# Attention scores in three banks, router results in the mixer's bank, queries loaded two steps ahead, and picks ahead of the residual's root

## The chip, the cores and the metric

The kernel runs on one core of a Trainium2 chip, in one launch. A core has TensorE for matrix products (PE in the profile, with its weight loads as PEld), VectorE (DVE), ScalarE (ACT), GpSimd (POOL), and SyncE (SP), which here only issues transfers. Products go to PSUM, which has eight banks of 512 float32 in each of 128 partitions. The metric is the device time of one execution in microseconds, lower is better.

## The reference

One layer of a hybrid diffusion backbone over 2048 latent tokens of width 1024, in float32, with 256 context tokens. Cut to what matters here:

```
h   = modulate(rms_norm(x), shift1, scale1);  proj = h @ w_in
att = attention of 8 heads over a window of +-128 tokens, all context keys and one sink logit per head
hy  = gated long convolution of the other half of the channels
x   = x + g1 * (concat(rms_norm(att), rms_norm(hy)) @ w_out)
h2  = modulate(rms_norm(x), shift2, scale2)
logits = h2 @ router          # 4 groups and 32 experts: the best group, in it the two best experts
x   = x + g2 * sum over the two experts of gate * (silu(h2 @ w1) * (h2 @ w3)) @ w2
```

An attention tile is 128 queries against 640 keys: 256 of the context, and 384 of the window, called local here. Queries and keys have 64 channels a head. The 8 heads share 2 key heads.

## The kernel before, in words

The program has six stages. The change lies in the fifth (`stage5`, from line 1641) and in the few loads for it at the end of the stage before. The fifth takes 16 tiles of 128 tokens through attention, the output projection (the mixer), the residual, the router and the placing of each token's record in its expert's list. The sixth stage runs the experts from those lists.

`pipeline` (line 1633) runs steps -1 to 18 for each engine, written out without a loop. In step t an engine works on five tiles at once: scores of tile t+1, values of t, projection of t-1 (`project`), residual and router of t-2 (`route`), and placing of t-3 (`place`). The order within a step is written by hand for every engine, and engines meet by semaphores only. So each engine does its list in order, and a wait at one place holds all behind it.

TensorE's list (`step` from line 1920) goes by heads. `head(p)` first transposes pieces of tile t's exponentials (groups of four 128x128 transposes, ten groups, numbered c0 to c9 by `turns`, line 1766) and then multiplies queries and keys of head p of tile t+1: a context product of 256 columns (line 1943) and a local product of 384 (line 1945). They use two halves of the array's rows, and each is two passes in the trace, since the data are float32. Score bank pair `S` has two banks, the context's part in the first and the local part in the second, and every head writes there once VectorE has read the head before (semaphore `sm`). Only for tiles 0 and 1 do odd heads use the mixer's pair `M` instead (`score_banks`, line 1768).

Between heads stand the other tiles' products: after head 3 eight transposes of the normalised residual (line 1981) into `M` and the whole first half of the value product, 20 products (`tile_values(0)`, line 1957); after head 4 the prefix products over the picks (lines 1989, 1990) into bank `R`; after head 6 the eight transposes of the normalised mixer row (line 1999) into `M`; after head 7 the router's 16 products (line 2007) into `R`, and the second half of the value product. The step ends with two times 24 products of the projection (lines 1971 to 1973, in float32r parts high and low) with four transposes of the values between them (line 1965).

VectorE's `head(p)` adds the mask and takes the maximum in one instruction over 640 columns (line 2128) and makes the exponential's bias (line 2132). Among the heads it normalises the residual (line 2186, after head 2), modulates half of its transpose (line 2193, after head 4; ScalarE does the other half, line 2080), copies the prefix (line 2208), and makes the mixer's low part (line 2214, before head 7); after head 7 it adds the router's bias (line 2220) and picks group and experts in some 20 small instructions. ScalarE copies each transposed group from `PT` (line 2035), does the exponentials (line 2041), squares (lines 2065, 2102, 2103), and the mixer's high part (line 2088). The normalised mixer row is a tile of its own, `mixn` (lines 2249, 2250).

GpSimd does, in order: the root of the residual's variance (lines 1847, 1839), the picks as rows of zeros and ones (lines 1856 to 1864), gate weights, slots and two indirect stores (line 1902), then the root of the mixer's variances (lines 1910, 1839). SP's list loads, a step ahead, the queries of a tile (line 1791) and its hyena rows (line 1797), the residual's input (line 1800), and stores two rows (lines 1807, 1809).

Of the kernel before, what the change touches and what calls it, by code (L numbers as in the profile page):

```python
# [27 lines left out]
ALU = mybir.AluOpType  # L28
ACT = mybir.ActivationFunctionType
AX = mybir.AxisListType  # L30
# [1155 lines left out]
def stage4(e, g):  # L1186
# [24 lines left out]
    with e.stage(clear=True) as st:  # L1211
# [50 lines left out]
        def _(sp):  # L1262
# [55 lines left out]
            sp.dma_start(g.mask[:, :, :], i["mask"].rearrange("p (a k) -> p a k", a=3)).then_inc(ld_att, 16)  # L1318
# [4 lines left out]
            sp.wait_ge(ld_att, 16 * 5)  # L1323
# [317 lines left out]
def stage5(e, g):  # L1641
# [3 lines left out]
    with e.stage(clear=False) as st:  # L1645
# [3 lines left out]
        woh = e.sb(st, "woh", [P, KT, D], F32R)  # L1649
        rw = e.sb(st, "rw", [P, KT, NG + NE])  # L1650
        rb = e.sb(st, "rb", [P, NG + NE])
        g1 = e.sb(st, "g1row", [P, D])
        mask, sink = g.mask, g.sink
        e.sb(st, "mask_room", [P, 3, KEYS])
        e.sb(st, "sink_room", [P, NH])
        e.sb(st, "qb0_room", [2 * HD, NH, P])
# [19 lines left out]
        mixn = e.sb(st, "mixn", [P, 2, HW])  # L1676
# [18 lines left out]
        S = e.ps(st, "S", [P, 2 * 512])  # L1695
# [3 lines left out]
        R = e.ps(st, "R", [P, 512])  # L1699
# [68 lines left out]
        def score_banks(tile, p):  # L1768
            if tile.n < 2 and p % 2:
                return M[:, :, :].rearrange("p a b -> p (a b)")  # L1770
            return S

        @block.sync
        def _(sp):
            def step(t, scores, values, project, route, place):
                if t.n == NT:
# [5 lines left out]
                    for q in range(4):  # L1782
                        sp.dma_start(quarters[q * (P // 4):(q + 1) * (P // 4), :],
                                     g.gate_dram[D + q * (D // 4):D + (q + 1) * (D // 4)].partition_broadcast(P // 4)).then_inc(ld_lead, 16)
                if scores:
                    b = t.back(-1)
                    wait(sp, qk, 8 * (b.n - 1))
                    for part in (slice(0, HD), slice(HD, 2 * HD)):
                        nq = max(b.n, 1)
                        if b.n != 1:  # L1790
                            sp.dma_start(qb[nq % 2][part, :, :], g.q_dram[nq:nq + 1].rearrange("a d h t -> (a d) h t"))\
                              .then_inc(ld_q[nq % 2], 16)
                    wait(sp, mxn, b.n - 1)
                    if isinstance(b.n, int) and b.n == 0:
                        sp.dma_start(wo[:, KT // 2:, :], i["w_out"][0, D // 2:].rearrange("(k p) n -> p k n", p=P)).then_inc(ld_wo, 16)
                        sp.wait_ge(g.last_gated, 16)
                    sp.dma_start(mix[b.par][:, 1, :], g.hyo_dram[bass.ds(b.n * P, P), :]).then_inc(ld_h[b.par], 16)
# [6 lines left out]
                if route:  # L1804
# [4 lines left out]
                    sp.dma_start(g.xn_dram[bass.ds(b.n * P, P), :], xn[b.par][:, :]).then_inc(st_x[b.par], 16)  # L1809
                if t.n == NT + 1:  # L1810
# [11 lines left out]
        def _(pool):  # L1822
# [18 lines left out]
            def step(t, scores, values, project, route, place):  # L1841
                if route:

                    b = t.back(2)
                    pool.wait_ge(sq2, b.n + 1)
                    pool.sem_inc(passed_p, 1)
                    do(pool.tensor_scalar(n2[:, 2:3], n2[:, 3:4], 1.0 / D, EPS, ALU.mult, ALU.add))
                    rsqrt(n2[:, 0:1], n2[:, 2:3], 1).then_inc(n2d, 1)
                if place:

                    pl = t.back(3)
                    b = pl.par
# [11 lines left out]
                    pool.tensor_tensor(pick[:, b, 2, :], pick[:, b, 0, :], pick[:, b, 1, :], ALU.add).then_inc(picked, 1)  # L1864
                    def weights():
# [51 lines left out]
        def _(pe):  # L1917
            pe.wait_ge(setup, 6)

            def step(t, scores, values, project, route, place):  # L1920
                nx, pj, ro, pl = t.back(-1), t.back(1), t.back(2), t.back(3)

                def head(p):
                    if values:
                        for c in turns[p]:
# [9 lines left out]
                            ins.then_inc(tp, 1)  # L1935
                    if scores:
                        if p == 0 and nx.n:
                            pe.wait_ge(ld_q[nx.par], 32 * (nx.half + nx.par))
                        wait(pe, sm, 8 * nx.n + p - (1 if nx.n < 2 and p >= 1 else 0))
                        h = order[p]  # L1940
                        kv = h // 4
                        to = score_banks(nx, p)
                        pe.matmul(to[:, 512 - C:512], qb[nx.par][HD:2 * HD, h, :], g.kT[HD:2 * HD, kv, 0:C],  # L1943
                                  start=True, stop=True)
                        pe.matmul(to[:, 512:512 + 3 * P], qb[nx.par][0:HD, h, :],  # L1945
                                  g.kT[0:HD, kv, bass.ds(nx.n * P, 3 * P)], start=True, stop=True).then_inc(qk, 1)

                def tile_values(half):
# [3 lines left out]
                    for a in range(5):  # L1952
                        for kv in range(2):
                            v = g.v[:, a, kv * HD:(kv + 1) * HD] if a < 2 else \
                                g.v[:, t.n + a, kv * HD:(kv + 1) * HD]
# [3 lines left out]
                    ins.then_inc(pv, 1)  # L1959
# [16 lines left out]
                for p in range(4):  # L1976
                    head(p)
                if route:
# [5 lines left out]
                if values:  # L1984
                    tile_values(0)
                head(4)
                if place:
                    pe.wait_ge(picked, pl.n + 1)
                    pe.matmul(R[:, 64:64 + NE], upper[:, :], pick[:, pl.par, 2, :], start=True, stop=True)
                    pe.matmul(R[:, 128:128 + NE], ones[:, :].broadcast_to([P, P]), pick[:, pl.par, 2, :], start=True, stop=True).then_inc(px, 1)  # L1990
                for p in range(5, 7):
                    head(p)
# [829 lines left out]
```

## Time and profile before

| | |
|---|---|
| time, median of 3 runs | 2490.44 us (2489.55 to 2493.69) |
| the profiled execution | 2492.07 us, its span 2490.3 us |
| mean granted clock of TensorE | 0.962 |
| busy: TensorE, its weight loads | 2247.0 us (90%), 1536.1 us |
| busy: VectorE, ScalarE, GpSimd | 1339.8 us (54%), 1148.0 us (46%), 516.3 us (21%) |
| scores of the fifth stage, first and last start | 1003.0 us and 1524.6 us |

Rows of the timeline give start, duration, engine, line, operation, what is written and read, and the shape; "x8" merges eight in a row; in brackets stand the engine's idle time just before and what ended it. Starts count from the span's start. TensorE's rows overlap, as products are pipelined.

### The profile page before, as it was taken

The page shows a single profiled execution, that of the slowest core. Times are in us where ns is not written, and L with a number is a line of the kernel's source. Part 1 is how long each engine was busy: PE and PEld are TensorE (multiplying, and loading weights), DVE is VectorE, ACT ScalarE, POOL GpSimd, SP SyncE. Part 2 cuts the span into 40 slices and gives each one's busy share as a digit, 9 for nine tenths or more (in the row PEclk, how much of TensorE's full clock was granted, in tenths as well). Part 3 has the DMA queues.
Part 4 walks back from the last instruction along what each step waited for, and adds up shares of the span by engine and source line. Part 5 has one row for each costly group of instructions (what it writes and reads, how often), then busy time and mean ns, then how long its engine had stood idle before and what let it go on. Part 6 is the DMA issues. An engine that isn't in the chain of part 4 may idle for free. (4 is left out here: it accounts for less than half of the span.)

```text
span 2490.3 us, 42842 instructions
## 1 busy us (share of the span) xinstructions
PE 2247.0 (90%) x15061; PEld 1536.1 (62%) x15062; DVE 1339.8 (54%) x2309; ACT 1148.0 (46%) x2065; POOL 516.3 (21%) x842
## 2 busy tenths in 40 slices
PE   5998999999989998799999999669899999899997
PEld 2336777888756675366666666546566666555665
DVE  4456785232345554545555554357556766455764
ACT  4567222122234443645545554146456656455663
POOL 2671110000011010002212222321222122222221
PEclk8999999999989998899999999779999999999999
DMA  8893223222473633421222121559888997777994
GB/s 301 284 277 106 57 54 93 60 68 67 105 194 88 152 76 110 127 59 57 77 77 60 57 77 56 203 176 313 284 266 284 315 336 254 246 231 248 309 308 135
DMA packets 241312, 413.61 MB, mean 166 GB/s; under 512 B 25555, under 2 KB 128859, under 8 KB 236115
## 3 DMA queue, kind: packets, MB, share of 16 engines
q1 hardware_dynamic: 197248, 353.84, 43.5%
q0 software_dynamic: 18800, 44.71, 7.5%
q10 hardware_dynamic: 25125, 13.18, 1.9%
q8 instruction: 90, 1.47, 0.3%
q14 instruction: 49, 0.40, 0.1%
HBM read 344.44 MB, written 76.85 MB: 169 GB/s over the span
## 5 line engine op out<-in xcount | busy, mean ns | idle before, releaser
L937 PE MATMUL ps_proj<-sb_hTh,sb_winh 128*128 128x512 f32 x576 | 234.0, 406 | 5.3 <-DVE sb_hTl L1089 2.6
L2693 PE MATMUL ps_byp<-sb_w,sb_gT 128*128 128x512 f32 x512 | 234.3, 600 | 2.6 <-ACT sb_gT L2500 2.6
L939 PE MATMUL ps_proj<-sb_hTh,sb_winl 128*128 128x512 f32 x576 | 225.0, 391 | 0.0
L938 PE MATMUL ps_proj<-sb_hTl,sb_winh 128*128 128x512 f32 x576 | 224.7, 390 | 0.0
L2128 DVE CUSTOM_DVE_ANT_0 sb_lead<-ps_S,sb_mask 128x640 f32<-128x640 f32 x120 | 98.7, 822 | 115.6 <-PE ps_S L1945 115.6
L2693 PEld LDWEIGHTS ps_byp<-sb_w,sb_gT 128*128 128x128 f32 x512 | 92.5, 191 | 96.9 <-issue 92.3
L2041 ACT ACTIVATE sb_lead<-sb_lead,sb_nm 128x640 f32<-128x640 f32 x128 | 106.3, 830 | 82.5 <-DVE sb_nm L2132 81.9
L2035 ACT COPY sb_lead<-ps_PT 128x512 f32<-128x512 f32 x160 | 89.2, 580 | 87.4 <-PE ps_PT L1933 87.4
L1062 ACT COPY sb_rope_or_conv<-ps_proj 128x512 f32<-128x512 f32 x48 | 28.3, 589 | 219.1 <-PE ps_proj L939 144.9
L937 PEld LDWEIGHTS ps_proj<-sb_hTh,sb_winh 128*128 128x128 f32 x576 | 108.6, 189 | 33.5 <-issue 4.1
L938 PEld LDWEIGHTS ps_proj<-sb_hTl,sb_winh 128*128 128x128 f32 x576 | 108.7, 189 | 25.6 <-issue 4.1
L939 PEld LDWEIGHTS ps_proj<-sb_hTh,sb_winl 128*128 128x128 f32 x576 | 108.4, 188 | 23.2
L2407 DVE TENSOR_TENSOR sb_w1l<-sb_raw,sb_w1h 128x1024 fp32r<-128x1024 f32 x64 | 74.1, 1220 | 88.5 <-ACT sb_w1h L2470 88.5
L1943 PE MATMUL ps_S<-sb_kT,sb_qb 64*128 64x256 f32 x240 | 85.1, 435 | 40.4 <-DVE sb_mx L2128 34.4
L2407 DVE TENSOR_TENSOR sb_w1l<-sb_lead,sb_w1h 128x1024 fp32r<-128x1024 f32 x64 | 74.0, 1219 | 86.3 <-ACT sb_w1h L2470 86.3
L2682 PE MATMUL ps_bh<-sb_w1h,sb_bxh 128*128 128x512 f32 x256 | 110.6, 432 | 8.0 <-DVE sb_bxl L2421 8.0
L1563 DVE TENSOR_TENSOR sb_ab<-sb_ab,ps_gp 128x1024 f32<-128x1024 f32 x64 | 75.3, 1218 | 72.9 <-PE ps_gp L1370 72.9
L1945 PE MATMUL ps_S<-sb_kT,sb_qb 64*128 64x384 f32 x240 | 111.1, 544 | 0.0
L2502 ACT ACTIVATE sb_sg<-ps_bh 128x512 f32<-128x512 f32 x32 | 19.1, 598 | 190.8 <-PE ps_bh L2682 190.8
L1971 PE MATMUL ps_M<-sb_woh,sb_mixh 128*128 128x512 f32 x256 | 104.4, 408 | 0.0
L1145 DVE TENSOR_SCALAR sb_rope_or_conv<-sb_rope_or_conv,sb_cols 128x2048 f32<-128x2048 f32 x11 | 14.8, 1346 | 163.8 <-ACT sb_rope_or_conv L1062 163.8
L2682 PE MATMUL ps_bh<-sb_w1l,sb_bxh 128*128 128x512 f32 x256 | 102.5, 400 | 0.0
(335 smaller groups left out, 5424.6 us busy)
## 6 DMA issues: line engine op xcount, KB each, us to landing
sb_lead<-in_exp_w SPq DMA_DIRECT2D x32, 2048.0 KB, 13.5
sb_w<-in_exp_w SPq DMA_DIRECT2D x32, 2048.0 KB, 9.8
sb_raw<-in_exp_w SPq DMA_DIRECT2D x32, 2048.0 KB, 14.8
sb_ada<-in_ada_w SPq DMA_DIRECT2D x16, 1536.0 KB, 7.6
scr_filt<-sb_fout SPq DMA_DIRECT2D x128, 128.0 KB, 3.4
sb_yh<-scr_filt SPq DMA_DIRECT2D x64, 256.0 KB, 5.0
scr_hy_in<-sb_hcT ACTq DMA_DIRECT2D x12, 1024.0 KB, 5.5
sb_win<-in_w_in SPq DMA_DIRECT2D x9, 1024.0 KB, 6.0
```

Source lines behind the costliest of these rows:

```text
L937: pe.matmul(mp[:, r % 4, 0:N], a, high[:, k, :], start=(k == 0), stop=False)
L938: pe.matmul(mp[:, r % 4, 0:N], a, low[:, k, :], start=False, stop=False)
L939: ins = pe.matmul(mp[:, r % 4, 0:N], b, high[:, k, :], start=False, stop=(k == KT - 1))
L1943: pe.matmul(to[:, 512 - C:512], qb[nx.par][HD:2 * HD, h, :], g.kT[HD:2 * HD, kv, 0:C], start=True, stop=True)
L1945: pe.matmul(to[:, 512:512 + 3 * P], qb[nx.par][0:HD, h, :], g.kT[0:HD, kv, bass.ds(nx.n * P, 3 * P)], start=True, stop=True).then_inc(qk, 1)
L1971: pe.matmul(M[:, half, :], mixh[:, k, :], woh[:, k, cs], start=(k == 0), stop=False)
L2035: act.copy(pt[:, 4 * c:4 * c + 4, :].rearrange("p a t -> p (a t)"), PT[:, (t.par + c) % 2, :])\
L2041: act.activation(pr[:, p, :], pr[:, p, :], ACT.Exp, bias=nm[:, nx.par, p:p + 1], scale=SCALE, accum_out=rsum[:, nx.par, p:p + 1]).then_inc ...
L2128: ve.tensor_tensor_reduce(out=pr[:, p, :], in0=score_banks(nx, p)[:, 512 - C:512 + 3 * P], in1=mask[:, edge, :], scale=1.0, scalar=-3e38, ...
L2407: ve.tensor_tensor(piece(low[m], part), piece(raw13[par][:, m], part), piece(high[m], part).bitcast(F32), ALU.subtract).then_inc(lo[m], 1)
L2682: ins = pe.matmul(hp[:, m, :], a[:, k, :], b[m][:, k, :], start=(k == 0 and j == 0), stop=(k == KT - 1 and j == 2))
L2693: ins = pe.matmul(yp[:, part, :], gT[:, f, :], w2[par][:, f, part * 512:(part + 1) * 512], start=(f == 0), stop=(f == FT - 1), skip_group_ ...
```

## The change

- `S` has three banks. Even heads have their local scores at the end of the first bank, odd heads at the start of the third, and both their contexts in the second. So the local product of head p+1 is issued right behind the context product of head p (`local` in `products`), and only the context product waits for VectorE. For even heads the 640 columns are now local first and context second; the mask has 256 more zero columns for that, and `tile_values` takes the value rows in the matching order. The first head's local product of a tile is issued at the end of the step before. Tile 0 alone still uses `M` for odd heads.
- Bank `R` is gone: prefix and router products go to the first 128 columns of `M`'s second bank. New waits keep them apart: the prefix waits for the residual (`res`), the residual's transposes for the prefix copy (`pxr`), the mixer's transposes for the logits (`lgd`).
- On TensorE the prefix moves from behind head 4 to behind head 1; the first half of the value product is cut into pieces of 2, 2 and 1 key chunks behind heads 3, 4 and 5; the router's products move ahead of the mixer's transposes, and these stand between the last transposes of exponentials and the scores of head 7. VectorE's prefix copy and logits, and ScalarE's last copy, move along.
- GpSimd does the picks before the residual's root.
- `mixn` is gone: the mixer row is normalised in place, and ScalarE's squares are written to `h2T`, once the router is done with it.
- SP loads queries two steps ahead, and the hyena rows at the end of its step, behind the mixer's transposes (`t1`).

The diff, cut to its core:

```diff
-            sp.dma_start(g.mask[:, :, :], i["mask"].rearrange("p (a k) -> p a k", a=3)).then_inc(ld_att, 16)
+            keys = i["mask"].rearrange("p (a k) -> p a k", a=3)
+            sp.dma_start(g.mask[:, :, 0:C + 3 * P], keys).then_inc(ld_att, 16)
+            sp.dma_start(g.mask[:, :, C + 3 * P:], keys[:, :, 0:C]).then_inc(ld_att, 16)
...
-        S = e.ps(st, "S", [P, 2 * 512])
+        S = e.ps(st, "S", [P, 3 * 512])
...
-        R = e.ps(st, "R", [P, 512])
+        R = M[:, 1, 0:P]
+        scores_of = [S[:, 512 - 3 * P:512 + C], S[:, 1024 - C:1024 + 3 * P]]
+        local_of = [S[:, 512 - 3 * P:512], S[:, 1024:1024 + 3 * P]]
+        context_of = [S[:, 512:512 + C], S[:, 1024 - C:1024]]
...
+                def queries():
+                    b = t.back(-2)
+                    wait(sp, qk, 8 * (b.n - 1))
+                    for part in (slice(0, HD), slice(HD, 2 * HD)):
+                        sp.dma_start(qb[b.par][part, :, :], g.q_dram[b.n:b.n + 1].rearrange("a d h t -> (a d) h t"))\
+                          .then_inc(ld_q[b.par], 16)
...
+                if scores:
+                    b = t.back(-1)
+                    wait(sp, t1, b.n - 1)
+                    sp.dma_start(mix[b.par][:, 1, :], g.hyo_dram[bass.ds(b.n * P, P), :]).then_inc(ld_h[b.par], 16)
...
+                def local(tile, p):
+                    if p == 0 and tile.n:
+                        pe.wait_ge(ld_q[tile.par], 32 * (tile.half + tile.par))
+                    return pe.matmul(mixer_local if tile.n == 0 and p % 2 else local_of[p % 2], qb[tile.par][0:HD, order[p], :],
+                                     g.kT[0:HD, order[p] // 4, bass.ds(tile.n * P, 3 * P)], start=True, stop=True)
...
+                def products(p):
                     if scores:
...
+                        alone = nx.n == 0
+                        wait(pe, sm, 8 * nx.n + p - (1 if alone else 0))
+                        context = pe.matmul(mixer_context if alone and p % 2 else context_of[p % 2], qb[nx.par][HD:2 * HD, order[p], :],
+                                            g.kT[HD:2 * HD, order[p] // 4, 0:C], start=True, stop=True)
+                        if alone:
+                            context = local(nx, p)
+                        context.then_inc(qk, 1)
+                        if p + 1 == NH and nx.n + 1 < NT:
+                            wait(pe, sm, 8 * nx.n + p)
+                            local(nx.back(-1), 0)
+                        elif p + 1 < NH and not alone:
+                            local(nx, p + 1)
...
-                for p in range(4):
+                for p in range(2):
                     head(p)
+                if place:
+                    pe.wait_ge(picked, pl.n + 1)
+                    if route:
+                        pe.wait_ge(res, ro.n + 1)
+                    pe.matmul(R[:, 64:64 + NE], upper[:, :], pick[:, pl.par, 2, :], start=True, stop=True)
+                    pe.matmul(R[:, 96:96 + NE], ones[:, :].broadcast_to([P, P]), pick[:, pl.par, 2, :], start=True, stop=True).then_inc(px, 1)
+                for p in range(2, 4):
+                    head(p)
+                if place:
+                    pe.wait_ge(pxr, pl.n + 1)
...
                 if values:
-                    tile_values(0)
+                    tile_values(0, range(0, 2))
                 head(4)
...
+                if values:
+                    tile_values(0, range(2, 4))
+                head(5)
+                if values:
+                    tile_values(0, range(4, 5))
+                head(6)
                 if route:
                     pe.wait_ge(t2v, ro.n + 1)
                     pe.wait_ge(t2a, ro.n + 1)
+                    for k in range(KT):
+                        ins = pe.matmul(R[:, 0:NG + NE], h2T[:, k, :], rw[:, k, :], start=(k == 0), stop=(k == KT - 1))
+                    ins.then_inc(rt, 1)
+                turn_exponentials(7)
                 if project:
+                    if route:
+                        pe.wait_ge(lgd, ro.n + 1)
                     pe.wait_ge(mxn, pj.n + 1)
...
                     ins.then_inc(t1, 1)
-                head(7)
...
+                products(7)
                 if values:
                     tile_values(1)
```

## Rows read from the trace of the kernel before

**Rows 1.** Busy time of each engine, a steady step and the tail.

```profile
1114.00:1149.70 35.70, 33.30 (x202) 22.93 (x202) 19.36 (x59) 18.14 (x42) 8.61 (x26) 1.00 0.23 67
1576.00:1620.00 44.00, 27.16 (x110) 23.18 (x108) 15.99 (x60) 6.38 (x20) 16.44 (x52) 0.66 0.46 166
```

**Rows 2.** Waits from 1078 to 1541 us: total, times, longest.

```profile
PE ps_S L1943 <- DVE sb_mx L2128: 31.1, 53, 0.9
```

**Rows 3.** Timeline of TensorE and VectorE, heads 1 and 2 of a step.

```profile
1508.17 0.48 PE L1943 MATMUL ps_S<-sb_kT,sb_qb 64*128 64x256 f32 x1 [0.49 <-DVE sb_mx L2128]
...
1508.49 0.38 PE L1943 MATMUL ps_S<-sb_kT,sb_qb 64*128 64x256 f32 x1
1508.60 0.48 PE L1945 MATMUL ps_S<-sb_kT,sb_qb 64*128 64x384 f32 x1
...
1509.27 0.82 DVE L2128 CUSTOM_DVE_ANT_0 sb_lead<-ps_S,sb_mask 128x640 f32<-128x640 f32 x1 [0.91 <-PE ps_S L1945]
...
1510.16 0.48 PE L1943 MATMUL ps_S<-sb_kT,sb_qb 64*128 64x256 f32 x1 [0.49 <-DVE sb_mx L2128]
```

**Rows 4.** Timeline of TensorE, heads 4 to 6 of the same step.

```profile
1517.42 0.48 PE L1943 MATMUL ps_S<-sb_kT,sb_qb 64*128 64x256 f32 x1
...
1518.27 0.41 PE L1989 MATMUL ps_R<-sb_pick,sb_upper 128*128 128x32 f32 x2
...
1518.74 0.63 PE L1933 MATMUL ps_PT<-sb_ident,sb_lead 128*128 128x128 f32 x4
...
1520.26 0.66 PE L1933 MATMUL ps_PT<-sb_ident,sb_lead 128*128 128x128 f32 x4
...
1521.81 0.48 PE L1943 MATMUL ps_S<-sb_kT,sb_qb 64*128 64x256 f32 x1 [0.89 <-DVE sb_mx L2128]
```

**Rows 5.** The mixer's variance (line 1910, ns, first and last start).

```profile
L1910 POOL TENSOR_SCALAR sb_nw<-sb_ms x16: 181/188/195, 1044.6 to 1566.5; 128x2 f32<-128x2 f32 x16
```

**Rows 6.** Timeline of TensorE, the mixer's transposes to the router.

```profile
1522.66 1.09 PE L1999 MATMUL ps_M<-sb_ident,sb_mixn 128*128 128x128 f32 x8
...
1523.59 0.60 PE L1933 MATMUL ps_PT<-sb_ident,sb_lead 128*128 128x128 f32 x4
...
1524.12 0.48 PE L1943 MATMUL ps_S<-sb_kT,sb_qb 64*128 64x256 f32 x1
...
1524.96 1.98 PE L2007 MATMUL ps_R<-sb_rw,sb_h2T 128*128 128x36 f32 x16
```

**Rows 7.** Timeline of GpSimd in one step: root and last pick.

```profile
1508.31 0.19 POOL L1847 TENSOR_SCALAR sb_n<-sb_n 128x1 f32<-128x1 f32 x1 [5.06 <-ACT sb_xn L2065]
...
1511.14 0.25 POOL L1864 TENSOR_TENSOR sb_pick<-sb_pick 128x32 f32<-128x32 f32 x1 [0.17 <-POOL sb_pick L1861]
```

**Rows 8.** Timeline of step 16: mixer, router, copies, projection, logits.

```profile
1578.11 1.94 PE L1999 MATMUL ps_M<-sb_ident,sb_mixn 128*128 128x128 f32 x8 [0.89 <-DVE sb_h2T L2193]
...
1579.84 3.46 PE L2007 MATMUL ps_R<-sb_rw,sb_h2T 128*128 128x36 f32 x16
...
1580.08 1.01 ACT L2088 CAST sb_mixh<-ps_M 128x1024 fp32r<-128x1024 f32 x1 [2.08 <-PE ps_M L1999]
...
1581.13 1.23 DVE L2214 TENSOR_TENSOR sb_mixl<-ps_M,sb_mixh 128x1024 fp32r<-128x1024 f32 x1 [3.23 <-ACT sb_mixh L2088]
...
1583.11 0.77 PE L1971 MATMUL ps_M<-sb_woh,sb_mixh 128*128 128x512 f32 x1
...
1583.34 0.20 DVE L2220 TENSOR_TENSOR sb_lg<-ps_R,sb_rb 128x36 f32<-128x36 f32 x1 [0.99 <-PE ps_R L2007]
```

**Rows 9.** Transfers from 960 to 1002 us: count, KB, us to landing.

```profile
sb_mask<-in_mask SPq DMA_DIRECT2D x1, 960.0 KB, 6.5
```

**Rows 10.** Timeline of steps 0 and 1: value products and a reduction.

```profile
1023.06 4.54 PE L1957 MATMUL ps_OT<-sb_lead,sb_v 128*64 128x256 f32 x20 [3.10 <-ACT sb_lead L2035]
...
1030.03 0.82 DVE L2128 CUSTOM_DVE_ANT_0 sb_lead<-ps_S,sb_mask 128x640 f32<-128x640 f32 x1 [6.26 <-PE ps_S L1945]
...
1064.99 2.38 PE L1957 MATMUL ps_OT<-sb_lead,sb_v 128*64 128x256 f32 x20 [1.36 <-ACT sb_lead L2035]
```

More of the change, by code:

```diff
@@ L1649, in stage5 @@
         woh = e.sb(st, "woh", [P, KT, D], F32R)
+        mask, sink = g.mask, g.sink
+        e.sb(st, "mask_room", [P, 3, KEYS + C])
+        e.sb(st, "sink_room", [P, NH])
+        e.sb(st, "qb0_room", [2 * HD, NH, P])
         rw = e.sb(st, "rw", [P, KT, NG + NE])
@@ L1784, in step @@
                                      g.gate_dram[D + q * (D // 4):D + (q + 1) * (D // 4)].partition_broadcast(P // 4)).then_inc(ld_lead, 16)
+                def queries():
[4 more added lines that the diff above has]
+                          .then_inc(ld_q[b.par], 16)
+                if t.n + 2 < NT and t.n:
+                    queries()
                 if scores:
                     b = t.back(-1)
[L1787 to L1794, printed above, removed]
+                    if b.n == 0:
                         sp.dma_start(wo[:, KT // 2:, :], i["w_out"][0, D // 2:].rearrange("(k p) n -> p k n", p=P)).then_inc(ld_wo, 16)
                         sp.wait_ge(g.last_gated, 16)
-                    sp.dma_start(mix[b.par][:, 1, :], g.hyo_dram[bass.ds(b.n * P, P), :]).then_inc(ld_h[b.par], 16)
                 if values:
@@ L1935, in head, with tile_values @@
                             ins.then_inc(tp, 1)
+                def products(p):
                     if scores:
[L1937 to L1948, printed above, removed]
+                        alone = nx.n == 0
[10 more added lines that the diff above has]
+                            local(nx, p + 1)
+                def head(p):
+                    turn_exponentials(p)
+                    products(p)
+                def tile_values(half, chunks=range(5)):
                     pe.wait_ge(tc, 10 * t.n + 5 * half + 5)
@@ L1999, in step @@
                         ins = pe.transpose(M[:, k // 4, (k % 4) * P:(k % 4 + 1) * P],
[L2000 removed]
+                                           mix[pj.par][:, k // 4, (k % 4) * P:(k % 4 + 1) * P], g.ident[:, :])
                     ins.then_inc(t1, 1)
[L2002 to L2008 removed]
+                products(7)
                 if values:
@@ L2084, in step @@
                 head(6)
+                copies(7)
                 if project:
@@ L2181, in step @@
                     residual(ro, 1).then_inc(res, 1)
-                for p in range(3):
-                    head(p)
+                head(0)
+                head(1)
+                if place:
+                    ve.wait_ge(px, pl.n + 1)
+                    wait(ve, rec_ok, pl.n)
+                if place and pl.n == NT - 1:
+                    ve.wait_ge(based, 1)
+                    ve.sem_inc(passed, 1)
+                    ve.tensor_copy(pxs[:, 1, :], R[:, 96:96 + NE]).then_inc(pxr, 1)
+                    do(ve.tensor_tensor(pxs[:, 0, :], R[:, 64:64 + NE], base[:, :], ALU.add))
+                    do(ve.tensor_tensor(pos[:, :, :], pick[:, pl.par, 0:2, :], pxs[:, 0:1, :].broadcast_to([P, 2, NE]), ALU.mult))
+                    do(ve.tensor_reduce(out=selg[:, 0, 0:2], in_=pos[:, :, :], axis=AX.X, op=ALU.add))
+                    ve.tensor_copy(idx[:, pl.par, :], selg[:, 0, 0:2]).then_inc(placed, 1)
+                elif place:
+                    ve.tensor_copy(pxs[:, :, :], R[:, 64:64 + 2 * NE].rearrange("p (a b) -> p a b", a=2)).then_inc(pxr, 1)
+                head(2)
                 if route:
@@ L2236, in step @@
                     ve.wait_ge(ott, t.n + 1)
+                    wait(ve, t1, t.n - 1)
                     ve.tensor_tensor(mix[t.par][:, 0, :].rearrange("p (k h d) -> p h k d", k=2, h=4),
@@ L2247, in step @@
                     ve.wait_ge(mxr, t.n + 1)
-                    wait(ve, t1, t.n)
-                    ve.tensor_scalar(mixn[:, 0, :], mix[t.par][:, 0, :], nw[:, 0, 0:1], None, ALU.mult)
-                    ve.tensor_scalar(mixn[:, 1, :], mix[t.par][:, 1, :], nw[:, 0, 1:2], None, ALU.mult).then_inc(mxn, 1)
+                    for k in range(2):
+                        ins = ve.tensor_scalar(mix[t.par][:, k, :], mix[t.par][:, k, :], nw[:, 0, k:k + 1], None, ALU.mult)
+                    ins.then_inc(mxn, 1)
             pipeline(ve, step)
```

94 lines of the change are left out of this document (33 added, 61 removed).

## The prediction

> **What bounds it now.** I read the stretches first: a steady step of the attention-and-router stage keeps TensorE busy for 33.3 us of 35.7 at the full clock, VectorE for 19.4 and ScalarE for 18.1 [rows 1]. So TensorE's own order of work sets the step, and only what makes it wait can be won. The list of waits for the thirteen steps from 1078 to 1541 us names one wait of any size on TensorE: a score product waiting for VectorE to finish the masked maximum of an earlier head, 53 times, 31.1 us, 2.4 a step [rows 2]. The timeline of one step then shows where: 0.49 before head 1 and again before head 2 (head 3 repeats it), and 0.89 before head 6 [rows 3, 4]. The clock of the stage is the mixer's variance, once a tile: 16 of them from 1044.6 to 1566.5 [rows 5].
>
> **Heads 1 to 3.** TensorE and VectorE take turns on one pair of score banks: products at 1508.17, reduction at 1509.27, next products at 1510.16, a cycle of 1.99 [rows 3]. TensorE's own work in it is 1.44: 0.85 for the scores (1517.42 to 1518.27 [rows 4]) and 0.59 for four transposes: 0.53 to the next scores (1523.59 to 1524.12 [rows 6]) and some 0.06 more for the first of a group that follows scores (an estimate: the eight at 1522.66 take 0.93 to the next group, where 0.87 would be twice 0.44, the four's share without the change of shape). So 0.55 is lost each time. The change doesn't free the product from the reduction: the context product of head p still waits for the reduction of p-1, as both contexts share a bank. What leaves the cycle is the longer local product. The two run side by side; the context's last pass ends at 1508.49+0.38 = 1508.87, the local's at 1508.60+0.48 = 1509.08 [rows 3]. The reduction can start 0.21 earlier, and the cycle is 1.78. Gain 0.21 on heads 1 and 3. At head 2 the two prefix products now stand as well (1518.27 to 1518.74, 0.47 [rows 4], 0.45 without the first transpose's share): 1.44+0.45 = 1.89, so TensorE sets it, and the gain on 1.99 is 0.10; its old place gives 0.45 back. Together 0.97. From below 0.45, if the context product is no sooner done and only the prefix fills a stall; from above 1.65, all three stalls gone.
>
> The prefix is wanted about 4 us into the step (some 1509), and its picks end at 1511.14+0.25 = 1511.39 now, behind the residual's root on GpSimd. Root and picks together take 3.1 from 1508.31, where GpSimd had been idle for 5.06, since 1503.25 [rows 7]; the picks' inputs are a step old. In front of the root they end by 1503.25+3.1 = 1506.4 at the latest, before the root's input is there. Neither is late: cost nothing. It can't gain, as the root waits for ScalarE's square; it costs up to 0.5 a step if the picks start more than 2 us later than that.
>
> **Heads 4 to 7.** Head 6 waits because VectorE modulates a quarter tile between the reductions of heads 4 and 5: its scores could start at 1520.26+0.59 = 1520.85 and start at 1521.81, 0.96 later [rows 4]. Cutting the first value product puts 0.9 of TensorE's work between heads 4 and 5 and 0.45 between 5 and 6. I take the wait as gone, 0.96. Next late is the same reduction: with the chain laid out by the new order it is done within 0.1 of where head 6 wants it, so up to 0.4 may come back.
>
> The router's product now stands ahead of the mixer's transposes, and these wait until its logits are read out of the bank. A router product of 1.98 [rows 6], a signal of up to 0.19 (as from the local's end at 1509.08 to 1509.27 [rows 3]), 0.2 for the addition as in step 16 [rows 8] and 0.06 back make 2.24 to 2.43; TensorE has the router itself (1.9) and four transposes (0.44) to do, 2.34. New wait: between 0 and 0.6 (VectorE still in head 6), 0.1 taken, near the lower end. Behind it stand the mixer's transposes, and behind these the high and low copies (1.01 and 1.23 [rows 8]) that the projection waits for: 0.2+1.01+0.05+1.23+0.1 = 2.6 from the last transpose. Scores (0.85) and the second value product (2.3, as the first) lie beside them, 3.15. Cost nothing; with no cover it would be the whole 2.6.
>
> Cutting the value product also means more changes between products of 128x64, 64x128 and 128x128. By the four's 0.53 against 0.44 a change costs 0.09 [rows 6]. Two more pieces are 0.14 each with their first pair, and the router beside transposes saves one change: 0.15 a step, between 0 and 0.4. The Trainium skill (TensorEngine Tiling (Array Packing), Key Properties) has it that changing the tiling mode drains TensorE, which speaks against the cut; the 0.09 agrees that there is a price. What a full drain would make of the sum is rival D.
>
> Queries two steps ahead are wanted by the last products of a step and issued at its start, 30 us before. The hyena rows move behind the stores and the mixer's transposes and keep a third of a step. Each is at most 0.5 MB, and 0.96 MB of mask landed in 6.5 us [rows 9]: cost nothing, and 6.5 once at worst. The mask grows by 0.39 MB (128 rows of 3 times 256 numbers), before the last third of the stage ahead: nothing, at most 2.6 by the same row.
>
> **Sum of a steady step:** 0.97+0.96-0.10-0.15 = 1.68; thirteen give 21.8.
>
> **The ends.** Step 0: the whole first value product runs at the half clock (1.2 GHz) ahead of head 4, 4.54 from 1023.06, while VectorE idles 6.26 up to 1030.03 [rows 10]. With 8 of its 20 there, VectorE resumes some 2 earlier, but it is itself the bound from then on and TensorE is still slow: gain 1.3, between 0 and 2.7. Step 1: 1.36 before the second value product, which waits for a copy that ScalarE makes behind the mixer's [rows 10] and in the new order ahead of it; and the stalls of five heads, of which 1.4 goes: 2.8, between 1.4 and 4. Step 15: the prefix fills a wait, 0.4. Step 16 has neither scores nor values, so nothing lies beside the mixer's new place. Now: transposes 1578.11, router 1579.84, copies 1580.08 and 1581.13, projection 1583.11 [rows 8]. After: router at 1578.11, its logits 3.50 later (1579.84 to 1583.34), 0.26 for them, 1.97 from transposes to high copy, 1.05, 1.23 and 0.06: 1586.2, a loss of 3.1, in full, since the last tile's way to the router and its records is what the next stage waits for. Between 0 and 5.
>
> 21.8+1.3+2.8+0.4-3.1 = 23.2. The profiled execution took 2492.07 (its span 2490.3), 1.6 above the median of 2490.44: 2468.9 by the one and 2467.2 by the other. I predict 2467.
>
> **Rivals.** (A) The context product is no sooner done than before: the cycle stays 1.99, a steady step loses 0.52 of its gain, 6.8 in all: 2474. For it: both products start within 0.01 of each other in one array. Against: the ends of their passes [rows 3].
> (B) Slower: the mixer's copies become the bound. ScalarE makes the high copy behind the last transposed copy, an exponential before it and the four modulations; if that queue runs late by more than the cover (0.55) and the gain (1.68), the projection starts later than now. It decides at 2.2 of lateness; at 3.0 a step is 0.8 longer, 10 in all, with the ends' 1.4 still won: 2499. For it: an exponential and two copies of ScalarE are queued right there. Against: it is busy half the step.
> (C) Steps as forecast, a worse tail: TensorE sits still longer in step 16 and everything to 1620 runs at the half clock. That stretch has 27.16 busy at 0.66 [rows 1]; at 0.5 it is 27.16*(0.66/0.5-1) = 8.7 more: 2476. For it: the new idle of 2.4 ahead of the projection. Against: after the idle and slow step 0 [rows 10] the steady steps are back at the full clock [rows 1].
> (D) A full drain: if each of the four new edges cost a whole pass, 0.38 [rows 3], a step loses 1.5 less the 0.15 counted, 17.6 in all: 2485. Against: the 0.09.
>
> **Numbers.** Forecast 0.58, A 0.16, C 0.09, D 0.04, B 0.05; 0.08 that more of the 31 us is won than I count, 0.9 a step: 2455. The range 2456 to 2482 takes in A and C and leaves out B, D and that extreme. A difference under 0.2% (5 us) can't be told from none in this kernel. Faster: all but B and a part of the unforeseen, 0.92; same 0.03; slower 0.05.
>
> **What would show it.** The cycle of heads 1 and 3 at 1.78, or 1.99 if A; the wait of [rows 2] down from 31.1 to about 9 for as many steps; none at head 6; the 16 variances in 498 rather than 522; a wait of 0.1 of the mixer's transposes for the logits; step 16's projection 3 later behind its residual. A steady step shorter by less than 0.5 makes the prediction wrong, and so does a tail that loses more than 10.

## The result, and the profile after

The changed kernel takes 2467.40 us (median of 4 runs, 2466.78 to 2472.29) beside 2490.51 us of the kernel before: a ratio of 0.9897, 95% interval 0.9879 to 0.9915. Its profiled execution took 2467.45 us, span 2465.7.

The difference by stretches, from the starts of the same instructions in each trace (us; the second and third traces of before and the second of after come from the experiments below):

| | before | before_2 | before_3 | after | after_again |
|---|---|---|---|---|---|
| stage 4, first forward to last inverse product | 321.8 | 322.5 | 323.1 | 325.3 | 324.3 |
| first score product to first variance | 41.6 | 41.6 | 41.6 | 39.9 | 39.8 |
| the 16 variances, first to last | 521.9 | 521.9 | 522.0 | 496.6 | 496.8 |
| last variance to last record scatter | 56.3 | 56.4 | 56.3 | 58.8 | 60.1 |
| last scatter to first output row of stage 6 | 50.4 | 50.7 | 50.9 | 52.2 | 50.8 |
| stage 6, first to last output row | 807.2 | 806.1 | 804.1 | 801.5 | 807.3 |

All of the gain that repeats is in the second and third line, and the fourth gives some of it back. The last line moves by up to 5.8 us between executions of one kernel, and the first by 1.0 to 1.3. What lies ahead of the first line is not in the table; it takes 672 to 677 us and moves as well.

A steady step of after (windows; the columns are those of [rows 1]: length, busy time of TensorE, its weight loads, VectorE, ScalarE and GpSimd with their instructions, granted clock, share of the transfers, GB/s) keeps TensorE as busy as in [rows 1], in 1.9 us less; the tail is below it:

```profile
1484.80:1518.60 33.80, 33.17 (x203) 22.71 (x201) 19.58 (x60) 18.31 (x42) 8.71 (x27) 1.00 0.18 55
1553.00:1600.00 47.00, 25.69 (x105) 21.53 (x104) 16.21 (x62) 6.03 (x17) 15.03 (x47) 0.65 0.44 151
```

So the step lost idle time and no work. The list of waits from 1076 to 1520 us has the row that answers to [rows 2], and the list by source line the one for [rows 5]:

```profile
PE ps_S L1956 <- DVE sb_mx L2166: 7.4, 27, 0.4
...
L1919 POOL TENSOR_SCALAR sb_nw<-sb_ms x16: 182/190/197, 1046.6 to 1543.2; 128x2 f32<-128x2 f32 x16
```

31.1 - 7.4 = 23.7 us of waiting are gone, 1.82 a step, and a step is 1.79 shorter: without the first and last interval, 461.9 us for 13 became 438.6. Heads 1 and 2 (timeline of TensorE and VectorE, as [rows 3]):

```profile
1485.85 0.48 PE L1956 MATMUL ps_S<-sb_kT,sb_qb 64*128 64x256 f32 x1
...
1487.62 0.48 PE L1956 MATMUL ps_S<-sb_kT,sb_qb 64*128 64x256 f32 x1 [0.27 <-DVE sb_mx L2166]
...
1487.94 0.38 PE L1956 MATMUL ps_S<-sb_kT,sb_qb 64*128 64x256 f32 x1
1488.05 0.48 PE L1935 MATMUL ps_S<-sb_kT,sb_qb 64*128 64x384 f32 x1
1488.46 0.41 PE L2006 MATMUL ps_M<-sb_pick,sb_upper 128*128 128x32 f32 x2
...
1488.50 0.82 DVE L2166 CUSTOM_DVE_ANT_0 sb_lead<-ps_S,sb_mask 128x640 f32<-128x640 f32 x1 [0.69 <-PE ps_S L1956]
...
1489.49 0.48 PE L1956 MATMUL ps_S<-sb_kT,sb_qb 64*128 64x256 f32 x1
```

The reduction starts 0.18 behind the end of the context (1487.94 + 0.38) while the next local product still runs to 1488.53, and context follows context after 1.77 (1485.85 to 1487.62), where [rows 3] has 1.99. Head 2, with the prefix in front, waits for nothing. Heads 5 and 6 (TensorE, as [rows 4]) have the last two value pieces between them and no wait:

```profile
1496.15 1.08 PE L1980 MATMUL ps_OT<-sb_lead,sb_v 128*64 128x256 f32 x8
1497.16 0.66 PE L1948 MATMUL ps_PT<-sb_ident,sb_lead 128*128 128x128 f32 x4
...
1498.60 0.65 PE L1980 MATMUL ps_OT<-sb_lead,sb_v 128*64 128x256 f32 x4
1499.18 0.66 PE L1948 MATMUL ps_PT<-sb_ident,sb_lead 128*128 128x128 f32 x4
1499.77 0.48 PE L1956 MATMUL ps_S<-sb_kT,sb_qb 64*128 64x256 f32 x1
```

On GpSimd (as [rows 7]) the last pick starts 3.4 us ahead of the prefix at 1488.46, and the root still starts when ScalarE's square arrives:

```profile
1485.02 0.25 POOL L1865 TENSOR_TENSOR sb_pick<-sb_pick 128x32 f32<-128x32 f32 x1 [0.17 <-POOL sb_pick L1862]
1487.98 0.19 POOL L1870 TENSOR_SCALAR sb_n<-sb_n 128x1 f32<-128x1 f32 x1 [2.70 <-ACT sb_xn L2099]
```

Step 16 (as [rows 8]) has router, logits, mixer transposes, copies and projection one behind the other:

```profile
1554.85 3.60 PE L2031 MATMUL ps_M<-sb_rw,sb_h2T 128*128 128x36 f32 x16 [1.69 <-ACT sb_h2T L2114]
...
1558.48 0.20 DVE L2253 TENSOR_TENSOR sb_lg<-ps_M,sb_rb 128x36 f32<-128x36 f32 x1 [3.92 <-PE ps_M L2031]
...
1558.74 1.97 PE L2039 MATMUL ps_M<-sb_ident,sb_mix 128*128 128x128 f32 x8 [0.29 <-DVE sb_lg L2253]
...
1560.74 1.01 ACT L2123 CAST sb_mixh<-ps_M 128x1024 fp32r<-128x1024 f32 x1 [6.04 <-PE ps_M L2039]
...
1561.79 1.23 DVE L2257 TENSOR_TENSOR sb_mixl<-ps_M,sb_mixh 128x1024 fp32r<-128x1024 f32 x1 [3.11 <-ACT sb_mixh L2123]
...
1563.07 0.79 PE L1995 MATMUL ps_M<-sb_woh,sb_mixh 128*128 128x512 f32 x1 [2.36 <-DVE sb_mixl L2257]
```

The residual of the tile before ends at 1547.99 and the projection starts 15.1 later; in before it was 11.8 (1571.29 to 1583.11 [rows 8]).

### The profile page after: what moved, and what is told of

It is laid out like the page before. It is cut to its first block and busy times, and to the rows that moved or that the text cites. A ratio compares the mean times of both kernels' runs of the same rounds, so it can differ in the third digit from the quotient of the medians.

```text
span 2465.7 us, 42932 instructions
## 1 busy us (share of the span) xinstructions
PE 2244.9 (91%) x15061; PEld 1530.9 (62%) x15062; DVE 1342.2 (54%) x2309; ACT 1151.4 (47%) x2065; POOL 518.7 (21%) x842
## 5 line engine op out<-in xcount | busy, mean ns | idle before, releaser
L939 PEld LDWEIGHTS ps_proj<-sb_hTh,sb_winl 128*128 128x128 f32 x576 | 108.5, 188 | 23.2
L1935 PE MATMUL ps_S<-sb_kT,sb_qb 64*128 64x384 f32 x248 | 116.8, 552 | 0.1
L2543 ACT ACTIVATE sb_sg<-ps_bh 128x512 f32<-128x512 f32 x32 | 19.1, 598 | 186.3 <-PE ps_bh L2723 186.3
L2723 PE MATMUL ps_bh<-sb_w1h,sb_bxl 128*128 128x512 f32 x256 | 101.4, 396 | 0.0
```

The costliest lines, as they stand in the source:

```text
L939: ins = pe.matmul(mp[:, r % 4, 0:N], b, high[:, k, :], start=False, stop=(k == KT - 1))
L1935: return pe.matmul(mixer_local if tile.n == 0 and p % 2 else local_of[p % 2], qb[tile.par][0:HD, order[p], :], g.kT[0:HD, order[p] // 4, b ...
L2723: ins = pe.matmul(hp[:, m, :], a[:, k, :], b[m][:, k, :], start=(k == 0 and j == 0), stop=(k == KT - 1 and j == 2))
```

## Experiments

Each kernel but the last two, which are the kernel before, is the changed kernel or a kernel named, with one edit; after_again has none. Times are medians; ratios are to the kernel before beside it, with 95% intervals.

**The value product whole again (values_whole).**

```diff
-                    tile_values(0, range(0, 2))
+                    tile_values(0)
...
-                    tile_values(0, range(2, 4))
...
-                    tile_values(0, range(4, 5))
```

> The first half of the value product stands whole behind head 3 again; all else is the changed kernel. Theory (the cut of the value product pays): heads 5 and 6 lose their cover. With 20 value matmuls (2.39 us) ahead of head 4, its reduction, VectorE's 1.36 us of residual copies and head 5's reduction follow one another while TensorE has only one turn and one pair of products per head, so head 5 waits some 0.3 us and head 6 some 1.0 us, and the two extra changes of shape (0.14 us each) are saved: +1.0 us in each of 14 steps, 2475 to 2482 us, centre 2479, and the trace has a wait of 0.7 to 1.1 us for the reduction at head 6. Rival (TensorE is busy for 98% of a step whatever the order): no wait comes back and the saved changes of shape show: 2464 to 2466 us.

2490.87 us (12 runs, 2483.31 to 2496.42), ratio 0.9989 (0.9974 to 1.0004): nearly all of the change's gain is gone, more than either theory gave. The 16 variances take 515.8 (19.1 more than after), and 4.0 more lie ahead of the first. Timeline of TensorE, value product, head 6:

```profile
1506.10 2.38 PE L1980 MATMUL ps_OT<-sb_lead,sb_v 128*64 128x256 f32 x20
1508.41 1.09 PE L1948 MATMUL ps_PT<-sb_ident,sb_lead 128*128 128x128 f32 x8
...
1513.47 0.48 PE L1956 MATMUL ps_S<-sb_kT,sb_qb 64*128 64x256 f32 x1 [0.76 <-DVE sb_mx L2161]
```

The wait at head 6 is back, 0.76, and 0.27 at head 5. The whole product holds TensorE for 2.31 (to 1508.41); in three pieces it is 1.01 + 1.01 + 0.58 = 2.60, so the cut costs 0.29, as the prediction had it (0.14 for each of the two added pieces). Ten of the 13 steady steps take 34.64 on average, 0.90 more than after, as the theory has it. The other three take 36.1, and there the clock is not whole (windows, one step of each kind):

```profile
1148.17:1184.15 35.98, 34.32 (x202) 24.06 (x200) 19.25 (x60) 18.00 (x43) 8.63 (x26) 0.95 0.22 67
1184.15:1218.81 34.66, 33.00 (x202) 22.71 (x202) 19.48 (x60) 18.23 (x44) 8.63 (x26) 1.00 0.25 69
```

Step 15 takes 31.99 (27.60 after), its granted clock 0.89. So the clock fell as well, in some steps, and that is what the expectation left out. What makes it fall there is not shown: all 13 steps have the same waits at heads 5 and 6, and the ten others keep 1.00, as does before, whose steps wait longer, 2.4 us each ([rows 2]; its clock is 1.00 from 1046 to 1570 us).

**Local products behind the reduction again (local_behind).**

```diff
-                        elif p + 1 < NH and not alone:
-                            local(nx, p + 1)
...
+                        local(nx, p).then_inc(qk, 1)
```

> The local products wait for the reduction with the context products, as in two banks; nothing is issued ahead, the rest is the changed kernel. Theory (a third bank shortens the cycle from one reduction to the next from 1.99 to 1.78 us): the cycle is 1.99 us again and heads 1 to 3 give back 0.2 to 0.5 us a step and head 0 up to 0.2: +0.5 us in each of 13 steps, 2471 to 2477 us, centre 2474. Rival (the context is no sooner done when issued alone, or the cycle is covered by other work): 2466 to 2469 us.

2469.76 us (6 runs), 0.9915 (0.9896 to 0.9933). The cycle is 1.99 again, as the waits of heads 1 and 3 show:

```profile
1486.12 0.48 PE L1956 MATMUL ps_S<-sb_kT,sb_qb 64*128 64x256 f32 x1 [0.49 <-DVE sb_mx L2159]
...
1490.11 0.48 PE L1956 MATMUL ps_S<-sb_kT,sb_qb 64*128 64x256 f32 x1 [0.49 <-DVE sb_mx L2159]
```

A steady step is 0.57 longer (34.31 for 33.74) and the 16 variances take 504.8, 8.1 more. The time rose by 2.4 only, less than the expected range, since from the first score to the first variance it took 36.6 in place of 39.9: TensorE's clock stayed at 1.0 from 1010 to 1040 us. Whether the edit or this one execution did that is not shown. The theory holds for the step; the total alone would not have told it from the rival.

**GpSimd's root ahead of the picks again (picks_behind).** 
```diff
+                if route:
+                    pool.wait_ge(sq2, t.n - 1)
...
                 if place:
...
-                if route:
-                    pool.wait_ge(sq2, t.n - 1)
...
```

> GpSimd takes the residual's root ahead of the picks, as the kernel before did; the rest is the changed kernel. Theory: the picks take 2.3 us and end 2.3 us behind the root, some 2.8 us later than TensorE comes to the prefix product behind head 1, so TensorE, which issues in order, stands there in each of 13 steps: +2.3 to 2.8 us a step, 2495 to 2505 us, centre 2500, and the waits show the prefix waiting for the picks. Rival (the order on GpSimd costs nothing, as the prediction priced it): 2466 to 2469 us.

2537.87 us (5 runs), 1.0187 (1.0166 to 1.0208): slower than before. TensorE (timeline of one step):

```profile
1506.59 0.64 PE L2006 MATMUL ps_M<-sb_pick,sb_upper 128*128 128x32 f32 x2 [2.89 <-POOL sb_pick L1871]
...
1507.46 1.09 PE L1948 MATMUL ps_PT<-sb_ident,sb_lead 128*128 128x128 f32 x4
1508.49 0.79 PE L1956 MATMUL ps_S<-sb_kT,sb_qb 64*128 64x256 f32 x1
```

The first of the 13 steps has no such stall; in the twelve others it is 2.6 to 2.9, about the 2.8 expected. But behind it transposes and scores run at half speed (four transposes 1.09 for 0.66, a context pass 0.79 for 0.48), so these steps are 3.6 to 7.1 us longer, not 2.3 to 2.8, at granted clocks of 0.95 to 0.87. The place was right and the price half.

**The router's own bank in step 16 (tail_own_bank).** 
```diff
+        RS = S[:, 1024:1024 + P]
...
-                    if route:
+                    if route and t.n != NT:
                         pe.wait_ge(lgd, ro.n + 1)
...
                     ins.then_inc(t1, 1)
+                if t.n == NT:
+                    pe.wait_ge(sm, 8 * NT)
+                    router(RS)
```

> In step 16 alone, where no scores are made, the router's results go to the third score bank, and the mixer transposes go ahead of the router again. Theory (the shared bank puts the router and the logits ahead of the last projection): the projection of step 16 starts 3 us sooner behind its residual, and all that follows comes 3 us sooner: 2463 to 2466 us, centre 2464.3. Rival (the end of stage 5 is covered by the loading of the first experts): the projection starts sooner and the time stays at 2467 to 2468 us.

2459.03 us (5 runs), 0.9877 (0.9855 to 0.9898). From the last variance to the last scatter 55.3 us in place of 58.8: 3.6 less. The time is 8.4 below the changed kernel's and under the expected range, but the rest lies in stretches that the edit does not touch (stage 4 took 3.2 less, stage 6 5.1 more). TensorE's order is that of [rows 8]:

```profile
1547.08 1.94 PE L2044 MATMUL ps_M<-sb_ident,sb_mix 128*128 128x128 f32 x8 [1.64 <-DVE sb_h2T L2253]
1548.82 3.46 PE L1988 MATMUL ps_S<-sb_rw,sb_h2T 128*128 128x36 f32 x16
1552.08 0.77 PE L2001 MATMUL ps_M<-sb_woh,sb_mixh 128*128 128x512 f32 x1
```

**The same kernel again (after_again).**

> The changed kernel itself once more, to see what of its stages repeats. If the 3.6 us that its stage 4 took longer than before's and the 5.7 us that its stage 6 took less belong to the change (the second mask transfer, the moved tables), this trace has them again: stage 4 325 us, stage 6 801.5 us. If they are where the clock and the weight transfers happened to fall, stage 4 lies between 321 and 326 us and stage 6 between 801 and 807 us without order, and the 16 variances are 496 to 497 us in either case; the time 2461 to 2472 us.

2467.32 us (5 runs), 0.9894 (0.9874 to 0.9914). The table above has its stretches: stage 5's 16 variances repeat to 0.2 us, stage 6 does not (807.3), and stage 4 (324.3) lies between the two expectations.

**TensorE kept busy in steps 0 and 1 (keep_busy).**

```diff
+                def keep_busy(n):
+                    for k in range(n):
+                        pe.transpose(M[:, k // 4 % 2, (k % 4) * P:(k % 4 + 1) * P], g.ident[:, :], g.ident[:, :])
```

> The changed kernel with idle transposes of the identity into the unused mixer bank: 5 behind the turns of heads 2 and 3, 15 ahead of the first value pieces and 5 ahead of the turned values in step 0, 3 and 14 at heads 0 and 1 of step 1. They compute nothing that is read. Theory (the gain of steps 0 and 1 went to stretches at half the clock that follow TensorE's waits): from 1015 to 1065 us the granted clock stays at 1.0, and from the first score product to the second variance it takes 65 to 67 us in place of 70.4: 2 to 6 us less in all, centre 4. Rival (VectorE's and ScalarE's chains set these steps, and the clock changes nothing): 70 us and the time of the changed kernel.

2462.38 us (5 runs), 0.9881 (0.9860 to 0.9902). The same work of step 1, from head 1's context to the second piece of the value product, in after and then in this kernel (windows):

```profile
1049.39:1059.16 9.77, 9.73 (x40) 4.45 (x40) 3.34 (x10) 6.17 (x13) 0.00 (x0) 0.65 0.00 0
```

```profile
1040.60:1048.70 8.10, 6.80 (x40) 3.38 (x40) 3.34 (x10) 6.17 (x13) 0.00 (x0) 1.00 0.00 0
```

The same 40 products take 1.67 less at the full clock, and no idle transpose lies among them. The first score to the first variance takes 36.9 (39.9), the first interval 28.78 (30.46, so these 40 products are all of its gain): 65.7 us in place of 70.4, and the clock is 1.00 from 1015 to 1065.

**The last projection early (tail_early).** TensorE's list of step 16 becomes this (`t1`: mixer transposes into `S`; `t2`: the residual's into `PT`), and ScalarE and VectorE make the high and low parts first.

```diff
+                if t.n == NT:
...
+                    ins.then_inc(t1, 1)
+                    prefix(RS)
...
+                    project_half(0, 0, KT // 2)
...
+                    ins.then_inc(t2, 1)
+                    project_half(0, KT // 2, KT)
...
+                    router(RS)
+                    project_half(1)
+                    return
```

> Only step 16 differs from the changed kernel: the mixer transposes of the last tile go into the score banks, which are free there, as the step's first work; its copies follow at once and its projection starts without waiting for the residual of the tile before, whose transposes go into the exponentials' banks and whose router goes into the third score bank, between parts of the projection. Theory (what the shared bank costs at the end is a chain of one tile's router ahead of the other's projection): the projection starts some 4 us behind the last variance's root in place of 19, and from the last variance to the last record scatter it takes 45 to 49 us in place of 58.8: 10 to 14 us less, centre 2455 us. Rival (the tail is set by the loading of the first experts or by GpSimd): 55 us or more and less than 4 us gained.

2454.39 us (5 runs), 0.9844 (0.9823 to 0.9866): 46.9 us in place of 58.8, 11.9 less. The projection starts 6.5 us behind the last variance (1539.54), where in after it was 19.8:

```profile
1546.06 0.47 PE L2006 MATMUL ps_M<-sb_woh,sb_mixh 128*128 128x512 f32 x1 [2.09 <-DVE sb_mixl L2276]
```

The tail was a chain of two tiles' work that need not wait for each other.

**Both edits in one kernel (both).** The two diffs above together.

> The idle transposes of steps 0 and 1 and the early projection of step 16 in one kernel. Theory: the two lie in different stretches and add up: 12 to 20 us less than the changed kernel, centre 2451 us. Rival: one of them gives nothing, and this equals the better of the two.

2451.88 us (5 runs), 0.9832 (0.9811 to 0.9853). The tail takes 46.9, and the first score to the second variance 37.95 + 28.79 = 66.7: they add up.

**TensorE kept busy in step 17 as well (warm_tail).**

```diff
+                if t.n == NT + 1:
+                    fill_in(16)
...
+                if t.n == NT + 1:
+                    fill_in(12)
...
+                if t.n == NT + 1:
+                    fill_in(11)
```

> The kernel with both the idle transposes and the early projection, and idle transposes into the free score banks also in step 17: 16 ahead of the prefix product, 12 ahead of the residual's transposes and 11 ahead of the router. They compute nothing that is read. Theory (after its waits TensorE does the last tile's transposes and router at half the clock, 1.94 and 3.60 us where a step in full clock takes 1.04 and 1.98, and all of the tail waits for them): from the last variance to the last record scatter it takes 44.0 to 45.0 us in place of 46.9, and the time is 2 to 3 us less. Rival (the end hangs on GpSimd's and VectorE's small operations): 46.5 us or more.

2450.01 us (5 runs), 0.9820 (0.9797 to 0.9843). The last router runs at the full clock (in `both` it took 3.60), yet the tail is 45.8 and not 44 to 45: from tile 14's prefix on it is 2.5 shorter, but that prefix came 1.4 later behind the last variance in this trace than in that of `both`. The delay lies in step 16, which the edit leaves alone: from 1541 to 1544.5 its projection ran at a granted clock of 0.52 here, and at 1.00 in `both`. A hit by half.

```profile
1564.24 1.95 PE L2086 MATMUL ps_M<-sb_rw,sb_h2T 128*128 128x36 f32 x16 [0.49 <-ACT sb_h2T L2175]
```

**The prefix in two places (prefix_split).**

```diff
+                turn_exponentials(1)
...
                     pe.matmul(R[:, 64:64 + NE], upper[:, :], pick[:, pl.par, 2, :], start=True, stop=True)
+                products(1)
+                turn_exponentials(2)
+                if place:
                     pe.matmul(R[:, 96:96 + NE], ones[:, :].broadcast_to([P, P]), pick[:, pl.par, 2, :], start=True, stop=True).then_inc(px, 1)
```

> The kernel with both, and the prefix product's two matmuls no longer together behind head 1 but one ahead of the context of head 1 and one ahead of that of head 2. Theory (what is left of a step's waits is 0.27 us at heads 1 and 3, and 0.45 us of prefix covers a wait of 0.27 us at head 2): split, they cover 0.22 us at each of the two heads: 0.18 us less in each of 13 steps, the 16 variances in 493 us in place of 495.2, and the wait for the reduction stays at head 3 alone. The time itself, 2 us less, is about what five rounds can tell. Rival (the cycle of the reductions sets heads 1 to 3 whatever is issued between): 495 us.

2448.03 us (5 runs), 0.9820 (0.9792 to 0.9847), and the 16 variances in 494.1: 1.1 less, not 2.3. The rival was as near:

```profile
1474.25 0.48 PE L1964 MATMUL ps_S<-sb_kT,sb_qb 64*128 64x256 f32 x1
...
1475.59 0.31 PE L2052 MATMUL ps_M<-sb_pick,sb_upper 128*128 128x32 f32 x2
1476.02 0.48 PE L1964 MATMUL ps_S<-sb_kT,sb_qb 64*128 64x256 f32 x1
...
1477.36 0.31 PE L2056 MATMUL ps_M<-sb_pick,sb_ones 128*128 128x32 f32 x2
1477.79 0.48 PE L1964 MATMUL ps_S<-sb_kT,sb_qb 64*128 64x256 f32 x1
```

Head 1's context comes 1.77 after head 0's with the prefix's first part ahead of it, as it did without: the cycle sets it. Only head 2 gains, from 1.87 (1487.62 to 1489.49 in after) to 1.77. `both`, warm_tail and prefix_split can't be ranked by their times; each beats the kernel before and the changed kernel.

**The kernel before again (before_2, before_3).**

> The kernel before once more, for its trace. Eleven traces with the change's loads at the end of stage 4 have that stage at 321.6 to 325.4 us (mean 323.4), the one of before at 321.8. If the second mask transfer costs something there, before stays at 321 to 322 us; if the stage's length is where the clock falls, before lies anywhere from 321 to 326 us. The 16 variances take 521 to 523 us either way.

> The same kernel a third time, for the same comparison: stage 4 at 321 to 322 us again if the second mask transfer is what lengthens it, anywhere from 321 to 326 us if not.

2488.74 and 2492.34 us, one run each. Stage 4 took 322.5 and 323.1 us, stage 6 806.1 and 804.1. Three traces of before (321.8 to 323.1) lie inside the eleven with the second mask transfer (321.6 to 325.4). The stage's length goes with its clock: TensorE has the half clock for 30.7 us of it in the shortest of the eleven and for 40 in the two longest, and for 33 to 34 in the three of before.

## Why the prediction was right

The forecast was 2467.0, the time 2467.4. Most terms were right. Two were mis-sized, step 1 and step 15. That the total came so close is luck in part: the second to fourth lines of the table give 1.7 + 25.3 - 2.5 = 24.5 where 23.2 was forecast; the two profiled executions differ by 24.6 and the medians by 23.1.

- Steady step, 1.68 forecast: 1.79. Undone alone, the third bank's cycle is worth 0.57 (0.52 forecast: 0.21 + 0.10 + 0.21), and the cut of the value product 0.90 (0.68 forecast: 0.96 less 0.28 for two pieces), as without it head 5 waits too. The remaining 0.32 comes by subtraction, and no run took it alone: the prediction has 0.48 for it (0.45 for the prefix's old place, less 0.10 for the logits, and 0.13 that the router's new place saves), and all that was not undone alone lies in it as well.
- The new wait for the logits was put at 0.1: in the step shown above the logits are added from 1502.62 and TensorE goes over to the mixer's transposes at 1502.89 without an idle entry.
- Shape changes, 0.15 a step: the cut's 0.29 is measured (0.28 forecast), the router's saved change is not, and the full drain of rival D (1.5 a step) is excluded.
- Picks at no cost: right, and only because they moved. With the root first the prefix's new place costs TensorE 2.6 to 2.9 us a step and its clock, 3.6 to 7.1 in all, where the prediction had up to 0.5 for late picks. The margin was 3.2 (last pick done at 1485.27, prefix at 1488.46).
- Step 0, 1.3: measured 1.7. Step 15, 0.4: measured 1.2, and no run took it apart. Step 16, a loss of 3.1: the projection starts 3.3 later behind its residual, the tail is 2.5 to 3.8 longer, and giving the router a bank of its own takes 3.6 back.
- Step 1, a gain of 2.8: the mis-sized term. The first interval fell by 0.7 only (31.18 to 30.46). The prediction took the waits of five heads as gone at the clock of [rows 10]; TensorE instead stood for 1.76 ahead of head 1 and ran the stretch behind it at a granted clock of 0.65 (above). Kept busy, the interval is 28.78, 2.4 less than before: the mechanism was there, and the clock took 1.7 of it back. In values_whole, where the clock is 1.00 in this interval, it is 29.16 with the value product whole.
- Mask, queries, hyena rows at nothing: stage 4 is 0.9 longer on the mean with the second mask transfer (323.4 in eleven traces, 322.5 in three), within the spread of either; whether some of that is the mask's stays open. Queries and hyena rows were not tried alone; no wait for them is in the list of waits.
- Rival A is excluded by the cycle of 1.77, B and D by the shorter step. C's mechanism is in the tail (clock 0.65), but hardly worse than before's 0.66: the tail is 2.5 to 3.8 longer, the size of the shared bank's 3.1 alone, without C's further 8.7.

Stage 6 alone differs by 5.8 us between two executions of the changed kernel. So a miss of 0.4 us says little of the working; the 16 variances do: 24 forecast (522 to 498; the terms add up to 21.8 + 2.8 + 0.4 = 25.0), 25.3 measured, within 0.2 in every trace of either kernel. In these 25.3 the steady steps (1.5 more than forecast) and step 15 (0.8 more) cover for step 1 (2.1 less).

## What to carry to other kernels

Read a stage by a marker that comes once a tile: it repeated to 0.2 us where the time moved by 5, and it showed what an experiment's total hid. When one engine bounds a step and takes turns with another, shorten what lies inside the turn (here the longer of two products) and put other tiles' work, cut small, where it stands; what is issued ahead of a product that waits on the turn gains nothing. An idle stretch on TensorE can be priced twice, once as idle and once as slow products behind it: here the 1.76 us ahead of step 1 and the 2.6 to 2.9 of picks_behind were, and before's waits of 0.49 and 0.89 were not.

## What the runs showed of the hardware

- A wait of 2.6 to 2.9 us, once in each of twelve steps, took the granted clock over a step from 1.00 to between 0.95 and 0.87, and products behind it ran at the half clock, 1.2 GHz (four transposes 1.09 for 0.66). The step lost 3.6 to 7.1 us for it. The Trainium skill (TensorE: Matmul & The Clock Gate, Part 1: The HAM clock gate) says that the clock follows how busy TensorE has been of late; these rows agree.
- How long TensorE waits in a step does not alone decide it: with waits of 0.27 and 0.76 at heads 5 and 6 the clock fell to 0.95 in three steps of thirteen and stayed at 1.00 in ten, and with before's 2.4 us in four waits it stayed at 1.00 in all. A wait of 2.09 ahead of step 16's projection cost it in warm_tail (0.52 from 1541 to 1544.5) and not in `both`. What makes the difference is not shown.
- Transposes that nothing reads hold the clock: with 47 of them in two steps it is 1.00 where it was 0.65 over the same 40 products, and 4.7 us are gained (70.4 to 65.7), though TensorE does more.
- Where the clock falls differs between executions of the same code: stage 4 takes 321.6 to 325.4 us with the same instructions, and in after the 32 transposes near its end take 6.43 us (986.91), in before 4.01 (985.73).

```profile
986.91 6.43 PE L1422 MATMUL ps_rg<-sb_ident,sb_yx 128*128 128x128 f32 x32 [2.02 <-ACT sb_yx L1519]
```
